# One tuned block kernel, one core: the recurrent cells' lead-in shortened and the order of work in the first three tiles re-dealt

## The chip, the core and the metric

The program runs on one core of a Trainium2 chip. The core has five instruction streams that run side by side and meet only through semaphores: TensorE (PE), VectorE (DVE), ScalarE (ACT), GpSimd (POOL) and SyncE (SP), which here only issues DMA transfers. The metric is the device time of one execution in microseconds (us), the median over runs. Lower is better.

## What is computed

One step of a diffusion backbone with a single layer, for 128 context tokens and 1024 latent tokens, model width 1024, all in float32. Cut to what matters:

```
x  : [128 context | 1024 latent] tokens, 1024 wide             9 tiles of 128 tokens
h  = modulate(rmsnorm(x));  z = h @ W_in                       project_in
m  = mlstm_mixer(z)          4 heads, forward and backward, chunked recurrence (C, n, m)
       context tokens start from C = 0;  latent ones from the cached C0
       h = num / max(|den|, exp(-m)),  C' = decay * C + sum(g k v^T)
a  = sink_attend(z)          8 heads, window of 128 neighbours + 128 cached keys
x += gate1 * [m || a] @ W_out
h2 = modulate(rmsnorm(x));  q = h2 @ w_q
(eidx, gates) = product-key top-16 of 16384, per token and for 8 heads
x += gate2 * sum_{128 picks} gates * gelu(h2 . U[eidx]) * V[eidx]
```

Results are the new x of all tokens, the context keys and values, and the context tile's final states of both directions (`new_c`, `new_m`).

## The kernel before, in words

The program first computes the conditioning vectors and `project_in` (about the first 430 us); these parts are the same in both versions. The rest is one block, `mix_and_experts`, with one program per engine.

**Pairs.** The last line of the reference is the bulk of it. Of each token's 128 experts two are handled at a time: one *pair* fetches two sets of 128 rows of 8 KB (`U` row and `V` row side by side, `fx_ring<-arg_uv,fx_eidx`, POOL, L1160), DVE makes the two dot products (L1946), ACT the gelu and the weights (L1626, L1630), and PE adds the weighted `V` rows into `fx_acc` (L1471, 8 matmuls). A tile has 64 pairs, r = 0 to 63. The ring has 8 buffers, so POOL fetches four pairs ahead: it issues the fetch of pair r+4 when PE has finished pair r. At r = 60 this fetch is the first of the next tile and also waits for that tile's `eidx` and `gates` (DVE, L1819 and L1830).

**What is woven in.** The other work of the layer stands between the pairs in steps. A *cell* is one direction of the recurrence for one tile (18 cells; cells 0 and 1 are the context tile's); it has three steps, called A, B and C here. A: ACT's column factors and PE's transposes (L1421, L1425), and DVE finishes the cell before (L1871 to L1882). B: PE multiplies with the state (`ml_c`, L1436) and makes the scores (L1440), ACT scales the first (`ml_num`, L1611). C: POOL masks the scores (L1200), DVE weights them (L1855), PE makes the new state's and the output's sums (L1449, L1456); ACT stores `ml_h`. The *mixer* of a tile has 15 steps (attention, norms, W_out at L1316). The *routing* of a tile has 51 steps (34 for its first half and 17 for its second): the query matmuls L1341, with w_q streamed in 512 KB chunks (`rt_wq`, two buffers) for the first three tiles and resident after that (`rt_w_q`), then top-k on DVE (L1718 to L1735) and the index arithmetic (L1789 to L1830).

**What sets the order.** `drive()` is run by every engine's program and weaves the same four sequences: per pair first `pair(t, r)`, then `pace(t, r)` routing steps, then `cells_in_pair(r)` cell steps (tile 0 alone, below `CELL_PAIRS`), then one mixer step if `due(t, r)`. Ahead of the pairs stand mixer(0), the first 34 steps of route(0) and 25 of the 57 cell steps: the lead-in. On each engine instructions run in exactly this order, so a step that waits also holds up the pair behind it. All mixers have to be done in tile 2, where w_q is loaded whole at r = `WQ_AT` and then stays.

**The lead-in on SP and POOL.** Behind cell 0 and again behind cell 1 SP stores the context state (`result_new_c`, `result_new_m`), waits for both stores to land, and loads `arg_c`, the cached state, into the same buffer `ml_c` (L1086 to L1089), before the next loads. The outputs `ml_h` of a cell go to memory (ACT, L1574) and come back as `at_mix` and `at_h_square` (SP, L1002 and L1003) to be added by POOL (L1139). DVE's program begins the block with `sink_negated` (L1957), which waits for two small transfers, `sink` and `mh_g`.

## Time and profile before

| | |
|---|---|
| median of 3 runs | 3743.84 us (3740.32 to 3746.13) |
| the profiled execution | 3733.24 us, span 3731.5 us |
| busy: PE, DVE | 2683.4 us (72%), 2458.7 us (66%) |
| busy: POOL, ACT | 1444.8 us (39%), 1003.4 us (27%) |
| DMA over the span | 1369.04 MB, mean 367 GB/s |
| first fetch issued / first pair's matmuls | 577.31 us / 597.36 us |
| longest part of the chain that ended last | DMA `fx_ring<-arg_uv,fx_eidx`, 34% |

No engine is busy through the span; the page's strip of the DMA engines' share is, from about 600 us on, and the table of stretches in the rows below says where it isn't. A stretch's row has the busy time of each engine, the granted PE clock as a share of full speed, the share of time in which the 16 DMA engines were at work (packets' times overlap a little, so a full stretch reads 1.00 to 1.02), and GB/s. A row of the timeline is one instruction or a run of like ones: start, duration, engine, line, operation, and in brackets how long its engine stood idle before it and what released it.

### The profile page before, as it was taken

How to read it: one execution, taken by the hardware profiler on the slowest of the kernel's cores; microseconds unless marked ns; L12 is line 12 of the kernel's file. 1: busy time of each engine (PE TensorE's matmuls, PEld its weight loads, DVE VectorE, ACT ScalarE, POOL GpSimd, SP SyncE). 2: the span in 40 equal slices, each digit the busy share in tenths (PEclk: the TensorE clock that was granted, in tenths of full speed). 3: DMA queues.
4: the chain of work that ended last, by engine and by line, in shares of the span. 5: the costliest groups of instructions: out<-in, count | busy, mean ns of one | idle time of the engine just before them, and what ended most of it. 6: DMA issues, size and time to landing. Idle time of an engine off the chain costs nothing.

```text
span 3731.5 us, 30884 instructions
## 1 busy us (share of the span) xinstructions
PE 2683.4 (72%) x9682; PEld 1041.3 (28%) x9682; DVE 2458.7 (66%) x5516; ACT 1003.4 (27%) x2707; POOL 1444.8 (39%) x1300
## 2 busy tenths in 40 slices
PE   7999885667878878867567657657656765765555
PEld 3455553333333434323112112112211211221111
DVE  3665447755776768656768676775867668586655
ACT  1232323343343344332122122212212121221111
POOL 0110114444344454443344444444444444444443
PEclk9999897879989998888688779788977977897777
DMA  7222548989899999999999999999999999999998
GB/s 295 98 98 86 189 140 335 357 349 411 343 414 406 416 377 408 370 395 412 379 427 426 426 421 427 419 425 422 414 427 418 427 416 425 423 421 427 413 427 367
DMA packets 225545, 1369.04 MB, mean 367 GB/s; under 512 B 25307, under 2 KB 36187, under 8 KB 76899
## 3 DMA queue, kind: packets, MB, share of 16 engines
q0 software_dynamic: 165888, 1208.03, 78.2%
q1 hardware_dynamic: 52000, 138.68, 10.0%
...
## 4 chain that ended last, share of the span: by engine, by line
DMA 38%; PE 21%; DVE 15%; POOL 5%; issue 5%; ACT 4%; SPq 0%; ACTq 0%; POOLq 0%; DVEq 0%
DMA fx_ring<-arg_uv,fx_eidx 34%; PE fx_acc L1471 12%; DVE fx_ring L1946 8%; POOL fx_ring L1160 5%; PE at_sP L1316 3%; ACT fx_weighted_pick L1630 2%; DMA rt_wq<-arg_w_q 2%; PE rt_qP L1341 1%; PE at_aP L1253 1%; DVE rt_rest L1809 1%; DVE rt_ab L1811 1%; DVE rt_rest L1807 1%; DMA rt_w_q<-arg_w_q 1%; ACT fx_gelu L1626 1%; PE at_sP L1237 1%
## 5 line engine op out<-in xcount | busy, mean ns | idle before, releaser
L1471 PE MATMUL fx_acc<-fx_ring,fx_weighted_pick 128*64 128x512 f32 x4608 | 1464.6, 769 | 874.9 <-ACT fx_weighted_pick L1630 846.1
L1160 POOL DMA_INDIRECT fx_ring<-arg_uv,fx_eidx x1152 | 1303.5, 1131 | 1804.1 <-PE fx_acc L1471 1513.5
L1946 DVE CUSTOM_DVE_ANT_0 fx_ring<-fx_ring,fx_h 128x1024 f32<-128x1024 f32 x1152 | 1413.2, 1240 | 721.4 <-DMA fx_ring<-arg_uv,fx_eidx 716.9
L1471 PEld LDWEIGHTS fx_acc<-fx_ring,fx_weighted_pick 128*64 128x64 f32 x4608 | 334.0, 162 | 1859.9 <-ACT fx_weighted_pick L1630 1313.2
L1626 ACT ACTIVATE fx_gelu<-fx_dot 128x2 f32<-128x2 f32 x576 | 117.2, 203 | 2041.4 <-DVE fx_dot L1946 2038.3
L424 PE MATMUL in_z<-w_in,in_hT 128*128 128x512 f32 (+1 forms) x864 | 352.0, 565 | 7.0 <-PEq L97 7.0
L1630 ACT ACTIVATE fx_weighted_pick<-fx_weighted_pick,fx_gelu 128x64 f32<-128x64 f32 x1152 | 338.3, 340 | 54.3 <-ACT fx_gelu L1626 0.7
L1341 PE MATMUL rt_qP<-rt_w_q,rt_h2T 128*128 128x512 f32 x384 | 193.6, 629 | 26.9 <-DMA rt_w_q<-arg_w_q 26.9
L424 PEld LDWEIGHTS in_z<-w_in,in_hT 128*128 128x128 f32 x864 | 163.6, 192 | 176.6 <-issue 171.3
L384 POOL COPY in_turned<-in_heads 128x320 f32<-128x320 f32 x9 | 9.1, 1010 | 320.4 <-DVE in_heads L579 320.4
L1316 PE MATMUL at_sP<-at_w_out,at_mixT 128*128 128x512 f32 x256 | 123.3, 626 | 0.0
L1341 PEld LDWEIGHTS rt_qP<-rt_w_q,rt_h2T 128*128 128x128 f32 x384 | 67.1, 194 | 155.2 <-issue 127.4
L1938 DVE TENSOR_TENSOR fx_weighted_pick<-fx_pick,fx_gates 128x512 f32<-128x512 f32 x144 | 101.0, 701 | 1.6
L1649 DVE CUSTOM_DVE_ANT_0 at_s<-at_sP,at_mask,at_sink_negated 128x512 f32<-128x512 f32 x64 | 47.0, 750 | 76.2 <-PE at_sP L1237 72.5
L1946 DVE DVE_READ_ACCUMULATOR2_ANT fx_dot<- 128x1 f32 x1152 | 94.9, 82 | 0.0
L1626 ACT ACT_TABLE_LOAD x71 | 91.1, 1283 | 1.3
L1341 PE MATMUL rt_qP<-rt_wq,rt_h2T 128*128 128x512 f32 x128 | 66.6, 646 | 22.2 <-DMA rt_wq<-arg_w_q 22.2
L631 DVE SCALAR_TENSOR_TENSOR in_ada_acc<-in_ada_w,silu,in_ada_acc 128x1024 f32<-128x1024 f32 x56 | 70.1, 1293 | 0.3
L1316 PEld LDWEIGHTS at_sP<-at_w_out,at_mixT 128*128 128x128 f32 x256 | 48.5, 200 | 75.7 <-issue 75.7
L1503 ACT ACTIVATE at_s<-at_s,at_negmax 128x512 f32<-128x512 f32 x64 | 45.9, 718 | 54.4 <-DVE at_negmax L1649 54.0
L1237 PE MATMUL at_sP<-att_kT,at_qT 64*128 64x384 f32 x128 | 58.4, 540 | 0.0
L1253 PE MATMUL at_aP<-att_v,at_pT 128*128 128x64 f32 x384 | 57.5, 289 | 0.0
...
## 6 DMA issues: line engine op xcount, KB each, us to landing
rt_wq<-arg_w_q SPq DMA_DIRECT2D x40, 512.0 KB, 7.8
fx_ring<-arg_uv,fx_eidx POOLq DMA_INDIRECT x1152, 12.4
in_ada_w<-arg_w_ada SPq DMA_DIRECT2D x32, 512.0 KB, 4.3
ml_qkT<-qkT_scratch SPq DMA_DIRECT2D x18, 512.0 KB, 6.3
...
w_in<-arg_w_in SPq DMA_DIRECT2D x16, 512.0 KB, 16.9
at_w_out<-arg_w_out SPq DMA_DIRECT2D x16, 512.0 KB, 13.0
rt_w_q<-arg_w_q SPq DMA_DIRECT2D x16, 512.0 KB, 25.7
```

Source lines behind the costliest of these rows:

```text
L424: mm = pe.matmul(zp[b % 3][:, 0:n], hT[par][:, k, :], g.w_in[:, k, c0:c0 + n], start=(k == 0), stop=(k == KD - 1))
L631: dve.scalar_tensor_tensor(ada_acc[cnd][:], ada_w[m % AW][:], g.silu[:, k, cnd:cnd + 1], ada_b[:] if k == 0 else ada_acc[cnd][:], ALU.mult ...
L1160: pool.indirect_dma_start(out=ring[j][:], out_offset=None, in_=io.uv, in_offset=bass.IndirectOffsetOnAxis(ap=eidx[t % 2][:, i:i + 1], axis=0),
L1237: pe.matmul(m.ST[h % 2][:, P:4 * P], lhs, g.akT[half, t * P:t * P + 3 * P], start=True, stop=True).then_inc(s_sc, 1)
L1253: mm = pe.matmul(aP[:, h * ADH:(h + 1) * ADH], m.pT[h % 2][:, j * P:(j + 1) * P], rhs, start=(j == 0), stop=(j == 3))
L1316: mm = pe.matmul(m.ST[half][:], m.mixT[:, j, :], m.w_out[:, j, half * 512:(half + 1) * 512], start=(j == 0), stop=(j == KD - 1))
L1341: mm = pe.matmul(banks[half][b][:], hq2T[:, k, :], w[:, b * 512:(b + 1) * 512], start=(k == 0), stop=(k == KD - 1))
L1471: mm = pe.matmul(acc[b][cg * TOKS:(cg + 1) * TOKS, :], wsel[:, i % (2 * FILL), :], ring[i % GROUP][:, D + b * 512:D + (b + 1) * 512], star ...
L1626: act.activation(gelu[:, sl], dot[:, sl], ACT.Gelu_apprx_tanh).then_inc(s_gelu, 1)
L1630: last = act.activation(wsel[:, i, :], wsel[:, i, :], ACT.Copy, scale=gelu[:, i:i + 1])
L1938: dve.tensor_tensor(wsel[:, lo:lo + FILL, :], pick[:].unsqueeze(1).to_broadcast([P, FILL, TOKS]), gates[t % 2][:, r * NC:r * NC + FILL].un ...
L1946: dve.tensor_tensor_reduce(out=ring[j][:, 0:D], in0=ring[j][:, 0:D], in1=h2r[t % 2][cg][:], scale=1.0, scalar=0.0, op0=ALU.mult, op1=ALU.a ...
```

## The change

**Lead-in.** The cached states are loaded up front, into two buffers that are free until the router starts (`rt_rest`, and the weighted-pick buffer), so that the context states' stores are no longer waited for. Cells 0 and 1 start from zero states: their multiplications with it, the scaling of the products and the clearing are dropped, and DVE copies in place of adding. Tile 0's two `ml_h` are added by POOL where they are, without a way through memory. `sink_negated` moves from DVE's head into mixer(0).

**Schedule.** In tile 0 the cell steps run on to r = 26 (one per pair, and two at r = 12, 15, 18, 21 and 24; before, two from r = 17 on); route(0)'s second half takes two of each three pairs up to r = 24 (before, each of the first 17); route(1) starts at r = 42 with two steps per pair up to r = 57 (before, at r = 40 with two in each third pair). Tile 1 takes a mixer step in every pair (before, in four of five), tile 2 has the remaining 30 (before 41), and w_q is loaded whole from r = 30 there (before 41), with route(3) one step per pair from r = 29 on (before, one or two from r = 40 on).

**ACT.** `drive` gets an argument `behind`; with it unset, which is how all five programs call it, cell steps follow their pair on every engine.

```
-    WQ_AT = 41
+    WQ_AT = 30
-    CELL_PAIRS = 25
+    CELL_PAIRS = 27
     def due(t, r):
         if t == 0:
-            return r >= CELL_PAIRS and (r < CELL_PAIRS + SUBS or r % 2 == 1)
-        if t == STREAMED - 1:
-            return r < WQ_AT
-        return r % 5 != 4
+            return r >= CELL_PAIRS and (r < CELL_PAIRS + SUBS or r % 2 == 0)
+        return r < WQ_AT if t == STREAMED - 1 else True
     def pace(t, r):
         if t == 0:
-            return int(r < 17) if r < CELL_PAIRS + SUBS else 1 + int(r % 3 == 0)
+            if r < CELL_PAIRS:
+                return int(r % 3 != 2 and r < 25)
+            return 0 if r < CELL_PAIRS + SUBS else 1 + int(r < 58)
         if t == STREAMED - 1:
-            return int(r < 17) if r < WQ_AT - 1 else 1 + r % 2
+            return int(r < 17) if r < WQ_AT - 1 else 1
         return 1
     def cells_in_pair(r):
-        return 1 if r < 17 else 2
+        return 2 if r >= CELL_PAIRS - 15 and r % 3 == CELL_PAIRS % 3 else 1
-    def drive(begin, pair, mixer, route, mlstm):
+    def drive(begin, pair, mixer, route, mlstm, behind=0):
...
+                if behind and t == 0 and 0 < r <= CELL_PAIRS:
+                    for _ in range(cells_in_pair(r - 1)):
+                        next(cells, None)
                 pair(t, r)
...
-                if t == 0 and r < CELL_PAIRS:
+                if not behind and t == 0 and r < CELL_PAIRS:
                     for _ in range(cells_in_pair(r)):
                         next(cells, None)
-                if t == 0 and r == CELL_PAIRS - 1:
-                    for _ in cells:
-                        pass
# SP
                         if u in (1, 2):
+                            sp.wait_ge(s_so[d], 16)
                             sp.wait_ge(s_cn, 4 * u)
                             sp.dma_start(io.new_c[d], cs[d][:]).then_inc(s_so[d], 16)
                             sp.dma_start(io.new_m[d], ...).then_inc(s_so[d], 16)
-                            sp.wait_ge(s_so[d], 32)
-                            sp.dma_start(cs[d][:], io.c0[d]).then_inc(s_so[d], 16)
                 load_cell(1)
+                for d in range(2):
+                    sp.dma_start(c0[d], io.c0[d]).then_inc(s_so[d], 16)
...
+                load_h(0)
# POOL, mixer(t), k == 4
-                            pool.wait_ge(s_hl, t * 32 + 32)
-                            c.link(pool.tensor_tensor(m.hs, m.hs, m.hq[:], ALU.add))
+                            if t:
+                                pool.wait_ge(s_hl, t * 32)
+                                c.link(pool.tensor_tensor(m.hs, m.hs, m.hq[:], ALU.add))
+                            else:
+                                pool.wait_ge(s_hd, 2)
+                                c.link(pool.tensor_tensor(m.hs, hd[0][:], hd[1][:], ALU.add))
# PE, step B
-                                mm = pe.matmul(R[p][:, j, 0:C1], qkT[d][:, h, :], cs[d][:, h, :], start=True, stop=True)
-                            mm.then_inc(s_i, 1)
+                                if t:
+                                    mm = pe.matmul(R[p][:, j, 0:C1], qkT[d][:, h, :], (c0[d] if t == 1 else cs[d])[:, h, :],
+                                                   start=True, stop=True)
+                            if t:
+                                mm.then_inc(s_i, 1)
# ACT, step B
-                        for p in range(2):
+                        for p in range(2 if u >= 2 else 0):
# DVE, mixer(0), k == 1
+                            dve.wait_ge(s_small, 32)
+                            ca.link(dve.tensor_scalar(nsink[:], sink[:], -1.0, None, ALU.mult))
# DVE, finish of a cell
-                            dve.scalar_tensor_tensor(cs[d][:, h, :], cs[d][:, h, :], kept(u, h), R[2 - p][:, j, 0:C1], ...)
+                            if u < 2:
+                                dve.tensor_copy(cs[d][:, h, :], R[2 - p][:, j, 0:C1]).then_inc(s_cn, 1)
+                            else:
+                                dve.scalar_tensor_tensor(cs[d][:, h, :], held_c[:, h, :], kept(u, h), R[2 - p][:, j, 0:C1], ...)
# DVE, head of the program
-                dve.wait_ge(s_small, 32)
-                dve.tensor_scalar(nsink[:], sink[:], -1.0, None, ALU.mult).then_inc(s_const, 1)
```

How the order changes on the engines that the prediction speaks of, at three places. (In these rows repeated instructions are counted as issued, half as many as a trace shows for a float32 matmul.)

SP in the lead-in, from the context state's first store on, before; `ml_qkT`, `ml_k` and `ml_v` are a cell's loads:

```order
L1086 DMA result_new_c<-ml_c 128x516
L1087 DMA result_new_m<-gate_max 4x1
L1089 DMA ml_c<-arg_c 128x516
L1073 DMA ml_qkT<-qkT_scratch 128x1024
L1074 DMA ml_k<-kv_scratch 128x512
L1075 DMA ml_v<-kv_scratch 128x4x128
L1086 DMA result_new_c<-ml_c 128x516
L1087 DMA result_new_m<-gate_max 4x1
L1089 DMA ml_c<-arg_c 128x516
L1002 DMA at_mix<-h_scratch 128x512
L1003 DMA at_h_square<-h_scratch 128x512
L1004 DMA at_sigmoid<-kv_scratch 128x512
```

The same place now:

```order
L1089 DMA result_new_c<-ml_c 128x516
L1090 DMA result_new_m<-gate_max 4x1
L1075 DMA ml_qkT<-qkT_scratch 128x1024
L1076 DMA ml_k<-kv_scratch 128x512
L1077 DMA ml_v<-kv_scratch 128x4x128
L1089 DMA result_new_c<-ml_c 128x516
L1090 DMA result_new_m<-gate_max 4x1
L1075 DMA ml_qkT<-qkT_scratch 128x1024
```

The loads of `arg_c` and of `h_scratch` are gone from between the cells' loads; the first stand at the program's head now (as `rt_rest<-arg_c` and `fx_weighted_pick<-arg_c`), where `at_sigmoid` went too.

PE in tile 0, pairs 17 to 19, before; L1471 heads each pair, `ml_` names are cells:

```order
L1471 MATMUL fx_acc<-fx_ring,fx_weighted_pick 64x512 x4
L1421 MATMUL rt_cP<-ident,ml_rfix 128x128
L1425 MATMUL at_sP<-gate_cum,sel 128x128 x4
L1436 MATMUL at_sP<-ml_c,ml_qkT 128x129 x2
L1436 MATMUL rt_qP<-ml_c,ml_qkT 128x129 x2
L1440 MATMUL at_sP<-ml_qkT 128x128 x4
L1471 MATMUL fx_acc<-fx_ring,fx_weighted_pick 64x512 x4
L1449 MATMUL rt_qP<-ml_v,ml_k 128x129 x2
L1456 MATMUL at_sP<-ml_v,ml_e 128x129 x2
L1449 MATMUL rt_qP<-ml_v,ml_k 128x129 x2
L1456 MATMUL at_sP<-ml_v,ml_e 128x129 x2
L1421 MATMUL rt_cP<-ident,ml_rfix 128x128
```

The same pairs 17 and 18 now, and the head of 19 (L1484 is the pair, L1461 and L1469 step C, L1430 and L1434 A, L1446 and L1452 B):

```order
L1484 MATMUL fx_acc<-fx_ring,fx_weighted_pick 64x512 x4
L1461 MATMUL rt_qP<-ml_v,ml_k 128x129 x2
L1469 MATMUL at_sP<-ml_v,ml_e 128x129 x2
L1461 MATMUL rt_qP<-ml_v,ml_k 128x129 x2
L1469 MATMUL at_sP<-ml_v,ml_e 128x129 x2
L1484 MATMUL fx_acc<-fx_ring,fx_weighted_pick 64x512 x4
L1430 MATMUL rt_cP<-ident,ml_rfix 128x128
L1434 MATMUL at_sP<-gate_cum,sel 128x128 x4
L1446 MATMUL at_sP<-ml_c,ml_qkT 128x129 x2
L1446 MATMUL rt_qP<-ml_c,ml_qkT 128x129 x2
L1452 MATMUL at_sP<-ml_qkT 128x128 x4
L1484 MATMUL fx_acc<-fx_ring,fx_weighted_pick 64x512 x4
```

Before, every pair here held two steps (A and B, then C and A); now pair 17 holds one (C), pair 18 two (A and B), pair 19 one.

DVE at the end of tile 0, the last pair (r = 63) and the head of tile 1, before; `fx_h_1` in a dot product says that it is tile 1's:

```order
L1811 TENSOR_REDUCE rt_ab<-rt_rest 128x64
L1807 TENSOR_TENSOR rt_rest<-rt_pos_partf,rt_iota 128x1024
L1809 TENSOR_TENSOR rt_rest<-rt_rest,rt_val 128x1024
L1811 TENSOR_REDUCE rt_ab<-rt_rest 128x64
L1819 SCALAR_TENSOR_TENSOR fx_eidx<-rt_ab 64x32 x4
L1823 TENSOR_REDUCE rt_gsum<-rt_gexp 128x4
L1824 RECIPROCAL rt_gsum<-rt_gsum 128x4
L1830 TENSOR_TENSOR fx_gates<-rt_gexp,rt_gsum 64x32 x4
L1938 TENSOR_TENSOR fx_weighted_pick<-fx_pick,fx_gates 128x512
L1946 ISA fx_ring,fx_dot<-fx_ring,fx_h_1_0 128x1024
```

Where the gates of tile 1 are made now, at r = 59, and the pair behind, still tile 0's:

```order
L1836 SCALAR_TENSOR_TENSOR fx_eidx<-rt_ab 64x32 x4
L1840 TENSOR_REDUCE rt_gsum<-rt_gexp 128x4
L1841 RECIPROCAL rt_gsum<-rt_gsum 128x4
L1847 TENSOR_TENSOR fx_gates<-rt_gexp,rt_gsum 64x32 x4
L1964 TENSOR_TENSOR fx_weighted_pick<-fx_pick,fx_gates 128x512
L1972 ISA fx_ring,fx_dot<-fx_ring,fx_h_0_0 128x1024
```

The last step of the routing's first half has moved from behind the tile's last dot products to behind those of pair 59, one pair ahead of the fetch that waits for it.

## Rows read from the trace of the kernel before

**Rows 1.** The page: DMA share in 40 slices of 93.3 us, and the gathers' queue.

```profile
DMA  7222548989899999999999999999999999999998
...
q0 software_dynamic: 165888, 1208.03, 78.2%
```

**Rows 2.** Busy time by stretches (us): engines, PE clock, DMA share, GB/s.

```profile
core 0: us, PE busy (x) PEld busy (x) DVE busy (x) ACT busy (x) POOL busy (x), PEclk, DMA share, GB/s
600.00:675.00 75.00, 51.95 (x260) 27.79 (x258) 58.58 (x177) 30.11 (x84) 38.77 (x40) 0.84 1.02 404
...
675.00:720.00 45.00, 31.02 (x153) 15.74 (x149) 34.55 (x68) 16.23 (x47) 20.93 (x23) 0.84 0.97 375
720.00:780.00 60.00, 37.76 (x193) 22.15 (x193) 33.90 (x73) 21.06 (x58) 24.90 (x26) 0.81 0.71 258
...
960.00:980.00 20.00, 14.43 (x86) 7.10 (x85) 14.09 (x48) 7.46 (x18) 4.07 (x4) 0.91 0.80 312
...
1010.00:1030.00 20.00, 17.25 (x68) 7.40 (x66) 13.38 (x27) 8.04 (x16) 3.49 (x4) 0.98 0.46 159
...
1310.00:1360.00 50.00, 37.22 (x191) 19.63 (x190) 38.09 (x74) 27.95 (x62) 27.61 (x22) 0.93 0.91 349
...
1500.00:1530.00 30.00, 24.34 (x114) 12.69 (x112) 24.38 (x48) 19.39 (x39) 13.47 (x12) 0.82 0.83 320
...
1765.00:1790.00 25.00, 14.79 (x63) 5.63 (x63) 22.86 (x50) 9.12 (x21) 7.10 (x7) 0.80 0.62 251
2000.00:2500.00 500.00, 314.60 (x1023) 86.35 (x1020) 357.33 (x823) 102.79 (x336) 221.21 (x198) 0.82 1.01 424
```

**Rows 3.** Timeline of POOL: cell 2, then the fetches that wait for routing.

```profile
458.61 1.04 POOL L1194 TENSOR_TENSOR ml_k<-ml_k,ml_cols 128x512 f32<-128x512 f32 x1 [12.23 <-DMA ml_v<-kv_scratch]
...
577.31 1.14 POOL L1160 DMA_INDIRECT fx_ring<-arg_uv,fx_eidx  x1 [61.05 <-DVE fx_gates L1830]
...
1025.59 0.94 POOL L1160 DMA_INDIRECT fx_ring<-arg_uv,fx_eidx  x1 [23.36 <-DVE fx_gates L1830]
...
1786.21 1.30 POOL L1160 DMA_INDIRECT fx_ring<-arg_uv,fx_eidx  x1 [15.07 <-DVE fx_gates L1830]
```

**Rows 4.** The chain that ended last, 425 to 480 us: start, us, what.

```profile
427.67 6.75 DMA at_mh_g_rt_ss<-arg_mh_g
...
461.53 5.09 DMA result_new_m<-gate_max
...
467.50 3.68 DMA at_h_square<-h_scratch
```

**Rows 5.** Timeline of PE in the lead-in, cell 2's first product.

```profile
461.98 1.20 PE L1436 MATMUL at_sP<-ml_c,ml_qkT 128*128 128x129 f32 x4 [5.14 <-DMA ml_c<-arg_c]
```

**Rows 6.** Timeline of PE, matmuls of pairs 12, 17 and 23 of tile 0.

```profile
673.72 3.68 PE L1471 MATMUL fx_acc<-fx_ring,fx_weighted_pick 128*64 128x512 f32 x8 [4.51 <-ACT fx_weighted_pick L1630]
...
708.02 1.94 PE L1471 MATMUL fx_acc<-fx_ring,fx_weighted_pick 128*64 128x512 f32 x8 [1.59 <-ACT fx_weighted_pick L1630]
...
770.33 1.94 PE L1471 MATMUL fx_acc<-fx_ring,fx_weighted_pick 128*64 128x512 f32 x8 [1.76 <-ACT fx_weighted_pick L1630]
```

**Rows 7.** Timeline of DVE: a cell's step C behind a pair's fetches.

```profile
735.21 0.69 DVE L1855 TENSOR_TENSOR ml_e<-at_sP,ml_e 128x512 f32<-128x512 f32 x1 [7.93 <-POOL ml_e L1200]
```

**Rows 8.** Timeline of PE: pair 57 of tile 0, with two query steps.

```profile
981.88 1.94 PE L1471 MATMUL fx_acc<-fx_ring,fx_weighted_pick 128*64 128x512 f32 x8
984.65 1.98 PE L1341 MATMUL rt_qP<-rt_wq,rt_h2T 128*128 128x512 f32 x4 [0.84 <-DMA rt_wq<-arg_w_q]
989.76 1.98 PE L1341 MATMUL rt_qP<-rt_wq,rt_h2T 128*128 128x512 f32 x4 [3.12 <-DMA rt_wq<-arg_w_q]
...
993.40 1.94 PE L1471 MATMUL fx_acc<-fx_ring,fx_weighted_pick 128*64 128x512 f32 x8
```

**Rows 9.** DMA issues: w_q chunks in 800 to 1010, then in 400 to 610 us.

```profile
rt_wq<-arg_w_q SPq DMA_DIRECT2D x15, 512.0 KB, 8.0
...
rt_wq<-arg_w_q SPq DMA_DIRECT2D x10, 512.0 KB, 5.4
```

More of the change, by code:

```diff
@@ L855, in mix_and_experts @@
         srest = flat[:, 0:4 * P].rearrange("p (h k) -> p h k", h=4)
+        early = [flat, wsel[:].rearrange("p s t -> p (s t)")]
+        c0 = [x[:, 0:MH * C1].rearrange("p (h n) -> p h n", h=MH) for x in early]
         qT = [qT0, sb("rt_qT1", [P, 4, P])]
@@ L1014, in mixer @@
                     for k in range(SUBS):
-                        if k == (3 if t == 0 else 0):
+                        if k == 0 and t:
                             load_h(t)
@@ L1127, in _ @@
                 store_y(TILES - 1)
+                for d in range(2):
+                    sp.wait_ge(s_so[d], 48)
                 sp.wait_ge(s_st, TILES * 16)
```

41 lines of the change are left out of this document (24 added, 17 removed).

## The prediction

> **What bounds the kernel now.** I read the page's strips first. From about 600 us on, the strip of the DMA engines' share is mostly 9, and the gathers' queue alone holds the 16 engines for 78.2% of the span [rows 1]. 1208.03 MB in 1152 gathers is 1.049 MB each, 2.097 MB for a pair's two. The row of the undisturbed tiles, 2000 to 2500 us, has a share of 1.01 at 424 GB/s while PE is busy for 315 of 500 us and DVE for 357 [rows 2]: there a pair costs 2.097 MB / 424 GB/s = 4.93 us, DMA decides, and no edit touches those tiles. So the change can only gain in two ways: the gathers start earlier, or stretches in which the DMA engines fall idle get shorter.
>
> The stretches come second [rows 2]. I count idle DMA as (1.01 - share) x width: 675 to 780 us, where two cell steps stand in each pair, 1.8 + 18.0 = 19.8 us; the join of tiles 0 and 1, 960 to 980 and 1010 to 1030 us, 4.2 + 11.0 = 15.2; tile 1, 1310 to 1360 us, 5.0; tile 2, 1500 to 1530 us, 5.4; the join of tiles 2 and 3, 1765 to 1790 us, 9.7. That is 55 us, the most that a better order could give. Third, the timeline of POOL says why the joins are idle: the next tile's first fetch waits 23.36 us for its gates at the one join, and 15.07 us at the other [rows 3].
>
> **The lead-in.** `sink_negated` at DVE's head waits for `mh_g`, which lands at 427.67 + 6.75 = 434.42 us [rows 4]; this wait goes. What is late next are the loads of cell 2: `ml_v` releases POOL at 458.61 us [rows 3], behind all that SP issued before, and two states and the sigmoid's input (0.79 MB, about 1.9 us at 424 GB/s) now lie ahead of them, so some 460.5 us. Before, PE began cell 2 at 461.98 us, released by `ml_c` [rows 5], which came only after the stores: -1.5 us. Behind it the second store's landing, 461.53 + 5.09 us, and the way of `ml_h` through memory, 3.68 us for its last piece [rows 4], leave mixer(0)'s path; the sum on POOL can follow the two cells directly. Of the 3.68 us I take 0.9, since cells 3 and 4 stand in the same order on PE and ACT. Sum -2.4. Ends: -0.5, if the loads slip by more than 1.9 us, and -5.2, if all of 3.68 comes on top. The dropped products, copies and clears are off this path, as the loads cover them; if they are not covered, dropping them is a gain inside the same end. The first fetch, at 577.31 us [rows 3], moves by this much, and all behind it. The argument `behind` is not passed by any engine, so ACT's order inside a pair is what it was: 0, and nothing stands behind the part of the change that speaks of ACT.
>
> **The cells in tile 0.** Before, pairs 12 to 16 with one step each took (708.02 - 673.72) / 5 = 6.9 us, and pairs 17 to 22 with two took (770.33 - 708.02) / 6 = 10.4 [rows 6]; the cost of a double pair is a chain, as where DVE stands for 7.93 us at a cell's step C because POOL's mask is queued behind two fetches [rows 7]. Fifteen pairs from r = 12 on, the last four at the DMA's pace, come to 5 x 6.9 + 6 x 10.4 + 4 x 4.93 = 116.6 us. Now they hold four doubles with work on all engines (r = 12, 15, 18, 21), nine with one step's work (r = 24 among them, whose second step is only DVE's finish) and two nearly empty ones: 4 x 10.4 + 9 x 6.9 + 2 x 4.93 = 113.6. That is -3. The first twelve pairs are full of DMA as it is (share 1.02 [rows 2]), so thinning route(0)'s steps there gives nothing. Ends: -18, if a lone double is fully covered by the four pairs of gathers that are queued ahead and the whole idle row goes, and +6, if each of nine singles still runs over by 0.7 us, because the steps of kind A and C have their waits in a single too. I take -3, nearer to the sum of measured periods.
>
> **The join of tiles 0 and 1.** The gates are made at r = 59 now, ahead of the fetch at r = 60. The wait of 23.36 us and with it the 15.2 us of idle DMA go. What replaces it: route(1)'s second query steps come two to a pair, in eight pairs (r = 45 to 48 and 52 to 55). Pair 57 of before had two: it took 993.40 - 981.88 = 11.5 us, and waited for both chunks of w_q, 0.84 and 3.12 us [rows 8], whose loads land 8.0 us after issue here, against 5.4 us in the lead-in with few gathers about [rows 9]. By bytes such a pair needs 4.93 + 2 x 0.524 MB / 424 GB/s = 7.4 us. Longer pairs eat the four pairs of fetches ahead, 20 us, and only beyond that does DMA fall idle. Four pairs in a row at 11.5 us eat 4 x 4.1 = 16 us, so the first four are covered, and the two groups have three pairs between them that refill little. I take 5 us of new idle: -10. Ends: -15 (no new idle) and +18 (eight times 11.5 - 7.4 = 4.1 us, 33 us, uncovered).
>
> Beside these rows, the 8.0 us to landing [rows 9], stands a rule of the Trainium skill, "DMA: Bandwidth & Descriptors", section "Queues, rings and completion order": a DMA engine takes turns between the queues that hold work, one packet from each. By it, as an estimate, a chunk of 0.524 MB that takes turns with the gathers would need 2 x 0.524 MB / 424 GB/s = 2.5 us, and no two-query pair would wait for its chunks. The row is three times longer, so I don't build on it; by it the term would be -15 and the sum 5 us lower, about 3722, and it is a part of the larger gain among the rivals.
>
> **Tiles 1 and 2, and the join behind them.** Tile 1 takes 64 mixer steps in place of 52. By the rows it has no idle DMA but 5.0 us at 1310 to 1360 us, where a pair's mixer step is an attention step; PE, DVE and ACT are each busy for under 40 of 50 us there, so more such pairs cost some waits, not an engine: I take +2, between -5 (that row closes) and +10 (it doubles and one more comes). Tile 2 loses eleven of 41 mixer steps: its 5.4 us shrink, -2 (-5 to 0). Loading w_q eleven pairs earlier moves the same 8.4 MB inside full stretches, 0. At the join of tiles 2 and 3 the gates are still made at r = 62, behind the fetch at r = 60, as before, with a step per pair ahead of it instead of two: of 9.7 us I take -1 (-4 to +2).
>
> **Sum.** -2.4 - 3 - 10 + 2 - 2 - 1 = -16.4 us. The profiled execution took 3733.24 us, its span of 3731.5 and 1.7 around it; less 16.4 that is 3716.8. It ran 10.6 us below the median of the runs shown, 3743.84; set against that median, the forecast is 3743.84 - 16.4 = 3727.4, rounded to 3727. The likeliest case's own range is 3716 to 3738.
>
> **Rivals.** Idle time that only moves: closing the join makes the pairs behind it start with the DMA full, and tile 1, now with a mixer step and a routing step in every pair, gives the gain back as small waits of 0.15 us in each of its 64 pairs, +10 in place of +2, while the cells' thinning comes to 0: -2.4 + 0 - 10 + 10 - 2 + 1 = -3.4, 3740. For it speaks the row at 1310 to 1360 us, where just this mixture already leaves DMA idle; against it that no engine is busy for over 80% of it.
>
> A larger gain: lone doubles are covered by the queued fetches, as the share of 1.02 up to 675 us suggests, the cells give -13, the join -15.2, tile 2 -5, and tile 1 nothing: -2.4 - 13 - 15.2 - 5 = -35.6, 3708. Against it: single pairs at 6.9 us don't win back the lead in fetches that a double of 10.4 us takes.
>
> Slower: the eight two-query pairs are bound by the chunks' landing, as pair 57 was, since two buffers can't run further ahead. The backlog is gone when the first group starts, because the attention steps stand there too. At 11.5 us each they lose 33 us and save 15.2: +18, with the other terms, -6.4, +11.4: 3755. It decides from the point where a two-query pair takes 7.4 + (15.2 + 6.4) / 8 = 10.1 us. Pair 57, the longest of its kind before, is above that; against it speaks that the landing time should fall to the 5.4 us of the lead-in once gathers thin out.
>
> **How the numbers follow.** The forecast 0.46, the idle that moves 0.24, the larger gain 0.16, slower 0.14. A measurement of this kernel can tell about 0.2% from no change, 7.5 us, so faster is below 3736.4 and slower above 3751.3. Faster: the forecast's case but for 0.03 of it, the larger gain, and 0.01 of the idle that moves, 0.43 + 0.16 + 0.01 = 0.60. Same: 0.03 + 0.23 = 0.26. Slower: 0.14. The range 3706 to 3750 leaves out half of the larger gain's case, 0.08, and most of the slower one, 0.12.
>
> **What would show it.** Right: no fetch of tile 1 waits for gates, and the DMA strip has no gap at the first join; the first fetch is issued about 2.4 us earlier; pairs 12 to 26 of tile 0 take about 114 us; the second join still shows a wait of some 14 us. Wrong: PE waits for `rt_wq` by some 4 us in each pair from 45 to 48 and 52 to 55, as in pair 57 of before, with DMA under 0.9 there; or the rows of tile 1 fall under a share of 1.0; or the first gather is not earlier.

## The result and the profile after

The changed kernel takes 3711.05 us (median of 4 runs, 3709.1 to 3713.84) where the kernel before took 3742.08 beside it (4 runs): a ratio of 0.9918, 95% interval 0.9901 to 0.9935. It is faster by 31 us; 16.4 us were forecast. Measured again on another chip it was 0.9941 (0.9922 to 0.9960), 20 us. The profiled execution took 3711.22 us, 22.0 less than that of before.

Nothing in tiles 3 to 8 changed: 2000 to 2500 us has the same 424 GB/s as in [rows 2]. So the 22 us are won ahead of tile 3, and one way of counting finds them: in a stretch that always has pairs to fetch, whatever is below those 424 GB/s is lost, width x (1 - GB/s / 424). Here are the stretches of busy time, with the same pairs in both kernels, in this order: tile 0's pairs 12 to 26, 27 to 44, 45 to 58; pair 59 to tile 1's pair 7; the rest of tile 1; tile 2's pairs 0 to 29 and 30 to 55; from there to tile 3's pair 3. The last two columns are the DMA share and GB/s. First the kernel before:

```profile
674.00:805.00 131.00, 80.36 (x372) 42.10 (x371) 74.26 (x155) 43.10 (x117) 48.98 (x52) 0.76 0.86 325
805.00:900.00 95.00, 77.21 (x324) 33.87 (x322) 60.23 (x110) 41.35 (x95) 49.62 (x41) 0.91 1.01 412
900.00:997.00 97.00, 75.58 (x367) 36.12 (x364) 61.05 (x153) 36.12 (x86) 36.83 (x33) 0.98 0.97 394
997.00:1083.00 86.00, 66.27 (x231) 26.55 (x232) 66.57 (x186) 26.01 (x64) 31.16 (x27) 0.84 0.88 358
1083.00:1415.00 332.00, 279.55 (x1134) 124.22 (x1135) 231.34 (x505) 132.91 (x309) 148.11 (x123) 0.90 0.99 404
1415.00:1589.00 174.00, 148.95 (x580) 67.33 (x578) 130.34 (x303) 71.82 (x165) 82.33 (x70) 0.86 0.97 386
1589.00:1753.00 164.00, 117.22 (x474) 47.19 (x476) 90.83 (x206) 45.89 (x121) 64.72 (x57) 0.86 1.00 402
1753.00:1818.00 65.00, 44.02 (x136) 12.89 (x132) 54.38 (x141) 15.43 (x45) 24.60 (x23) 0.71 0.86 354
```

and the changed one:

```profile
676.00:789.00 113.00, 74.55 (x359) 40.72 (x361) 79.97 (x181) 42.40 (x116) 51.71 (x54) 0.82 0.87 334
789.00:911.00 122.00, 93.11 (x338) 41.29 (x336) 62.26 (x117) 46.29 (x103) 49.28 (x41) 0.78 0.99 396
911.00:1032.00 121.00, 91.78 (x402) 44.02 (x400) 71.73 (x200) 41.88 (x95) 36.93 (x31) 0.90 0.84 317
1032.00:1100.00 68.00, 56.58 (x195) 21.62 (x196) 49.74 (x133) 20.02 (x53) 30.15 (x27) 0.86 1.00 408
1100.00:1422.00 322.00, 287.48 (x1256) 135.20 (x1252) 236.11 (x524) 148.99 (x331) 161.78 (x129) 0.96 1.01 418
1422.00:1587.00 165.00, 139.34 (x578) 62.30 (x578) 129.87 (x304) 74.62 (x167) 85.64 (x68) 0.92 1.01 416
1587.00:1732.00 145.00, 97.93 (x366) 33.18 (x366) 82.70 (x194) 30.63 (x96) 57.57 (x53) 0.88 1.01 425
1732.00:1798.00 66.00, 38.49 (x126) 11.46 (x128) 53.10 (x134) 15.21 (x45) 25.56 (x24) 0.77 0.92 385
```

| pairs | lost before, us | lost after | gain | forecast |
| --- | --- | --- | --- | --- |
| tile 0, 12 to 26 (cells) | 30.6 | 24.0 | 6.6 | 3 |
| 27 to 44 | 2.7 | 8.1 | -5.4 | 0 |
| 45 to 58 (two queries in a pair) | 6.9 | 30.5 | -23.6 | -5 |
| 59 to tile 1's 7 (the join) | 13.4 | 2.6 | 10.8 | 15 |
| tile 1, 8 to 63 | 15.7 | 4.6 | 11.1 | -2 |
| tile 2, 0 to 29 | 15.6 | 3.1 | 12.5 | 2, with the next |
| tile 2, 30 to 55 | 8.5 | -0.3 | 8.8 | |
| the join of tiles 2 and 3 | 10.7 | 6.1 | 4.6 | 1 |

The sum is 25.4 us; the first fetch comes 3.9 us later, which leaves 21.5 of the 22.0. The reader should see two things. The pairs with two query steps lost far more than was put down for them. And tiles 1 and 2, put down at nothing, brought 32 us: in [rows 2] only the worst 50 and 30 us of them had been read, and the rest of their loss stands in rows whose share is 0.97 to 1.0, too near to full for anyone to look twice.

The timeline of POOL after, at cell 2 and at the first fetches of tiles 0 and 3 (answering to [rows 3]); tile 1's first fetch waits for no gates:

```profile
461.49 1.04 POOL L1203 TENSOR_TENSOR ml_k<-ml_k,ml_cols 128x512 f32<-128x512 f32 x1 [16.69 <-DMA ml_v<-kv_scratch]
...
581.24 1.14 POOL L1170 DMA_INDIRECT fx_ring<-arg_uv,fx_eidx  x1 [61.94 <-DVE fx_gates L1847]
...
1765.50 1.30 POOL L1170 DMA_INDIRECT fx_ring<-arg_uv,fx_eidx  x1 [12.85 <-DVE fx_gates L1847]
```

The timeline of PE after, in pairs with two query steps, answers to [rows 8]: PE waits for the chunks of w_q in one pair after the other.

```profile
922.44 3.78 PE L1350 MATMUL rt_qP<-rt_wq,rt_h2T 128*128 128x512 f32 x4 [4.41 <-DMA rt_wq<-arg_w_q]
...
942.95 1.98 PE L1350 MATMUL rt_qP<-rt_wq,rt_h2T 128*128 128x512 f32 x4 [2.55 <-DMA rt_wq<-arg_w_q]
946.92 1.98 PE L1350 MATMUL rt_qP<-rt_wq,rt_h2T 128*128 128x512 f32 x4 [1.99 <-DMA rt_wq<-arg_w_q]
...
995.14 3.70 PE L1350 MATMUL rt_qP<-rt_wq,rt_h2T 128*128 128x512 f32 x8 [3.52 <-DMA rt_wq<-arg_w_q]
```

### The profile page after: what moved, and what is told of

Same layout as the page of the kernel before. It is cut to its first block, busy times and chain, and to the rows that moved or that the text cites. A ratio compares the mean times of both kernels' runs of the same rounds, so it can differ in the third digit from the quotient of the medians.

```text
span 3709.5 us, 30838 instructions
## 1 busy us (share of the span) xinstructions
PE 2654.0 (72%) x9666; PEld 1041.5 (28%) x9666; DVE 2448.3 (66%) x5516; ACT 1008.4 (27%) x2704; POOL 1449.9 (39%) x1298
## 4 chain that ended last, share of the span: by engine, by line
DMA 37%; PE 21%; DVE 14%; POOL 5%; issue 5%; ACT 5%; SPq 1%; ACTq 0%; POOLq 0%; DVEq 0%
DMA fx_ring<-arg_uv,fx_eidx 34%; PE fx_acc L1484 12%; DVE fx_ring L1972 7%; POOL fx_ring L1170 5%; PE at_sP L1325 3%; ACT fx_weighted_pick L1645 2%; PE rt_qP L1350 1%; PE at_aP L1262 1%; DVE rt_rest L1826 1%; DVE rt_ab L1828 1%; DVE rt_rest L1824 1%; DMA rt_wq<-arg_w_q 1%; DMA rt_w_q<-arg_w_q 1%; ACT fx_gelu L1641 1%; PE at_sP L1246 1%
## 5 line engine op out<-in xcount | busy, mean ns | idle before, releaser
L1484 PE MATMUL fx_acc<-fx_ring,fx_weighted_pick 128*64 128x512 f32 x4608 | 1436.3, 756 | 916.0 <-ACT fx_weighted_pick L1645 890.6
L1484 PEld LDWEIGHTS fx_acc<-fx_ring,fx_weighted_pick 128*64 128x64 f32 x4608 | 330.6, 160 | 1876.8 <-ACT fx_weighted_pick L1645 1348.3
L1350 PE MATMUL rt_qP<-rt_wq,rt_h2T 128*128 128x512 f32 x128 | 64.8, 637 | 15.6 <-DMA rt_wq<-arg_w_q 15.6
L1872 DVE TENSOR_TENSOR ml_e<-at_sP,ml_e 128x512 f32<-128x512 f32 x18 | 12.5, 692 | 82.1 <-POOL ml_e L1209 56.4
## 6 DMA issues: line engine op xcount, KB each, us to landing
ada_w<-arg_w_ada SPq DMA_DIRECT2D x8, 1024.0 KB, 13.4
```

The source lines that it names most:

```text
L1350: mm = pe.matmul(banks[half][b][:], hq2T[:, k, :], w[:, b * 512:(b + 1) * 512], start=(k == 0), stop=(k == KD - 1))
L1484: mm = pe.matmul(acc[b][cg * TOKS:(cg + 1) * TOKS, :], wsel[:, i % (2 * FILL), :], ring[i % GROUP][:, D + b * 512:D + (b + 1) * 512], star ...
```

## Experiments

Ratios are to the kernel before, run on the same chip, with 95% intervals. A "loss" is a stretch's lost DMA time. It is summed from the packets themselves here and in the expectations, which gives nearly what the GB/s give (3.6 us for tile 1 after, 4.6 by the table).

**Which part of the change.** `sched_only` is the kernel before with the new tables and `drive`, and with the old lead-in.

> The kernel before with the new order of steps in tiles 0 to 2 alone; its lead-in stays as it was. The changed kernel issued its first fetch at 581.24 us against 577.31 us before. Theory 1 (the new lead-in costs time, since TensorE has less to do there and its granted clock is lower, 0.73 against 0.79 from 430 to 500 us): the first fetch is back at about 577 us and the kernel is about 4 us faster than the changed one, near 3707 us. Theory 2 (the 4 us are the spread of one execution): no difference beyond 2 us, and the first fetch may lie anywhere from 576 to 582 us.

0.9942 (0.9922 to 0.9962), the same as the whole change measured again. The lead-in is worth nothing that shows: first fetches at 577.3, 578.9 and 579.9 us in three kernels with the old one, 575.5 to 581.2 with the new one.

`tiles12_before` is the changed kernel with tiles 1 and 2 dealt as before (w_q, and route(3) with it, one pair later).

```diff
-    WQ_AT = 30
+    WQ_AT = 42
-        return r < WQ_AT if t == STREAMED - 1 else True
+        return r < WQ_AT if t == STREAMED - 1 else r % 5 != 4
-            return int(r < 17) if r < WQ_AT - 1 else 1
+            return int(r < 17) if r < WQ_AT - 1 else 1 + r % 2
```

> The changed kernel with tiles 1 and 2 as before (mixer steps in four of five pairs of tile 1, 42 of them in tile 2, w_q whole from pair 42 on, route(3) from pair 41 on); lead-in and tile 0 stay changed. By the two traces tile 0 with its join cost 13 us more than before and tiles 1 and 2 gave 32 to 37 us. If so: 3738 to 3746 us, no faster than before. If the gain came from closing the join, as forecast: 3712 to 3720 us.

1.0003 (0.9989 to 1.0016). Without the new deal of tiles 1 and 2 there is no gain at all, so the new cells, the closed join and the crowded query pairs cancel.

`join_before` is the other half: only route(1)'s steps at the end of tile 0 are dealt as before.

```diff
-            return 0 if r < CELL_PAIRS + SUBS else 1 + int(r < 58)
+            return 0 if r < CELL_PAIRS + SUBS else 1 + int(r % 3 == 0)
```

> The changed kernel with tile 0's second routing half dealt as before (three pairs in one, two or one steps alternating by r % 3, not two in each pair up to 58). By the account of the two profiles the two-query pairs lose 24 us and the end of tile 0 gains 11 by the new deal, so the old one should be about 13 us faster than the changed kernel: ratio 0.988 to 0.990, lost time in pairs 45 to 59 under 12 us, POOL waiting 20 us or more for the gates at the first join. Rival, the lost time in the two-query pairs is covered by the gates that come earlier: 0.992, as the changed kernel.

0.9918 (0.9902 to 0.9934): no faster, the rival's number. Pairs 45 to 58 lost 11.2 us as I expected, but the end of tile 0 lost 24.7, more than the 13.1 of the kernel before, because POOL then waited 30.7 us for the gates: route(1) starts two pairs later than before. Inside the changed kernel the old deal and the new one can't be told apart; adding up stretches from two different kernels misled me.

`load_late` loads the resident w_q at tile 2's pair 41 and deals route(3) as before, with the mixers as changed.

> The changed kernel with the resident w_q loaded at pair 41 of tile 2 and the third routing's second half dealt one or two steps to a pair, both as before; the mixer steps stay as changed. In the kernel before PE waits 26.9 us for this load, in the changed one 8.4. Theory L, the earlier load is a part of the gain: the wait of some 25 us returns, pairs 30 to 55 of tile 2 lose 7 to 9 us again, the join about 5: 3723 where the changed kernel takes 3711, ratio 0.994 to 0.996. Rival, the load was hidden (as the forecast had it): 0.991 to 0.993, and tile 2 loses under 3 us there.

0.9942 (0.9922 to 0.9962), with no loss (-0.9 us) in pairs 30 to 55 and 9.9 us at the join. PE didn't wait for w_q at all, where the timeline of PE before has

```profile
1693.79 3.78 PE L1341 MATMUL rt_qP<-rt_w_q,rt_h2T 128*128 128x512 f32 x4 [26.91 <-DMA rt_w_q<-arg_w_q]
```

The ratio is theory L's, but it is also that of the changed kernel measured again (0.9941), and the rows of pairs 30 to 55 are the rival's, so the size stays open; what the rows exclude is that the load's time alone made that wait. With the mixers ended by pair 30 it was gone.

**Density or order.** The forecast had tile 1 as a matter of how many steps stand in it. The next two kernels pause tile 1's routing for eight pairs; the number of steps stays the same.

```diff
-        return 1
+        return int(not 17 <= r < 25)
```

> The changed kernel with route(2) paused in pairs 17 to 24 of tile 1, so that its index steps (28 to 33) fall on pairs 53 to 58, beside the attention steps (4 to 9) of a mixer; the number of steps in the tile is the same. Theory P (what steps meet decides): some 5 to 10 us of idle DMA appear in tile 1 from pair 50 on, and the kernel is 4 to 10 us slower than the changed one, 3715 to 3721 us. Theory D (how densely the mixers stand decides): no change, 3711 us within 3.

1.0001 (0.9987 to 1.0014). The pause alone takes back the whole gain, more than theory P had put down: 31 us in the traces (tile 1 loses 35.2 us where it lost 3.6), 22 us against `sched_only` on the same chip by the ratios.

> The kernel before with the same pause of route(2) in pairs 17 to 24 of tile 1; here it takes the index steps (28 to 33) off the attention steps (3 to 7) and puts them beside the W_out steps (10 to 14). Theory P: the idle DMA around 1310 to 1370 us of before, some 10 us, goes for the most part, and the kernel is 5 to 10 us faster than before, 3732 to 3737 us. Theory D: no change, 3742 us within 4.

0.9967 (0.9955 to 0.998): the same pause makes the kernel before faster, and its tile 1 loses 3.4 us where it lost 14.8. So in tile 1 it isn't density. It is which steps meet. In the changed kernel the steps that stream a chunk (6 to 13 and 20 to 27 of 34) fall between two mixers' loads: SP issues loads in pairs 18, 33 and 48, and the queries stand in pairs 23 to 30 and 37 to 44. With the pause both groups fall upon loads (queries in 31 to 38 and 45 to 52, loads in 34 and 49). In the kernel before one group did (loads in 41), and with its pause none does.

`index_late` pauses pairs 45 to 52 instead, where no query step stands.

> The changed kernel with a pause of route(2) in pairs 45 to 52 of tile 1, between its last query's work and its index steps: steps 28 to 33 stand at pairs 53 to 58, beside a mixer's steps 4 to 9, but all query steps stay where the changed kernel has them. The pause at pairs 17 to 24 moved both and cost 31 us of idle DMA in its trace. Theory I (index steps beside attention steps are what costs): about 10 us of it come back, as before lost around 1310 to 1370 us, so 0.25% slower than the changed kernel. Theory Q (the query steps cost, where their w_q chunks are queued beside a mixer's loads and its W_out steps): no loss here, within 3 us of the changed kernel, and PE waits for no chunk in tile 1.

0.9924 (0.9905 to 0.9942), and PE waits for no chunk in tile 1. Moving the index steps costs nothing that the ratio shows; the queries' place counts. The trace does lose 7.9 us in pairs 54 to 63 by GB/s, where the two traces of the changed kernel lose 2.8 and 4.7, so a smaller price of the index steps isn't excluded.

**Why a chunk comes late.** A mixer's loads and the chunks go through SP's one ring (q1), the gathers through q0. The DMA queues in the paused kernel, while chunks land (1356 to 1364 us) and while a mixer's loads do (1368 to 1372), as packets, MB and share of the 16 engines:

```profile
q0 software_dynamic: 285, 2.11, 64.0%
q1 hardware_dynamic: 305, 1.10, 35.5%
```

```profile
q0 software_dynamic: 184, 1.36, 80.4%
q1 hardware_dynamic: 187, 0.34, 22.2%
```

Both times the two queues moved about as many packets each, though a gather's packet, a row of 8 KB, is twice as large as a chunk's (4 KB) and four times as large as a load's (2 KB). As an estimate, a turn takes 16 x 4 us x (0.804 + 0.222) / 187 = 0.35 us, and 8 packets of each of three loads pass each engine: 8.4 us for 0.79 MB. A chunk queued behind them came 18.4 us after its issue, and PE waited:

```profile
1368.06 1.98 PE L1350 MATMUL rt_qP<-rt_wq,rt_h2T 128*128 128x512 f32 x4 [2.69 <-DMA rt_wq<-arg_w_q]
...
1381.09 3.78 PE L1350 MATMUL rt_qP<-rt_wq,rt_h2T 128*128 128x512 f32 x4 [5.52 <-DMA rt_wq<-arg_w_q]
```

In `phase_after_act`, `before_act` and `best_act` ACT issues those loads on its own queue:

```diff
+                        if k == 0 and t > 1:
+                            act.wait_ge(s_mT, t)
+                            act.dma_start(m.hs, g.h_dram[0, t]).then_inc(s_hl, 16)
+                            act.dma_start(m.hq[:], g.h_dram[1, t]).then_inc(s_hl, 16)
+                            act.dma_start(m.sg[:], g.kv_dram[t, :, 2 * MW:3 * MW]).then_inc(s_mo, 16)
```

> The changed kernel with the eight-pair pause in tile 1 (3735.7 us and 35.2 us of lost DMA time in tile 1 with the loads on SP's queue), and a mixer's three loads (h, its squares, the sigmoid) issued by ACT on its own queue for mixers 2 to 8. Theory Q, a chunk of the queries' weights waits in SP's ring behind 0.79 MB of a mixer's loads: they are no longer ahead of it, PE's wait for a chunk stays under 3 us, tile 1 loses under 15 us, and most of the 31 us comes back: ratio 0.993 to 0.996, about 3718 us where before takes 3740. Rival, the DMA engines simply have too many bytes in those pairs, whichever ring they are in: three queues take turns instead of two, the chunk is as late, ratio 0.999 to 1.001, and PE still waits over 5 us for a chunk.

0.9986 (0.9971 to 1.0001); PE's waits for chunks fell from 15.4 to 9.3 us, tile 1's loss to 28.1. The mechanism is there. Its price is small, 5.6 us by the two ratios, and their intervals overlap. Theory Q as the whole cause falls, as far as this edit tries it: it removed 6.1 of the 15.4 us.

> The kernel before with nothing changed but the queue of the mixer's loads (ACT's instead of SP's, mixers 2 to 8). It loses 14.8 us in tile 1 and 22.7 in tile 2 where queries and mixers meet. Theory Q: about half of that comes back, 10 to 18 us, ratio 0.995 to 0.997, with PE's waits for a chunk in tile 1 under 2 us in all (6.6 before). Rival, too many bytes: 0.999 to 1.001.

0.9982 (0.9968 to 0.9995): 7 us, less than expected; waits 4.5 us.

> The version with thinned-out query steps and the earlier third routing (ratio 0.9879), with the mixer's loads on ACT's queue. In it no query step meets a mixer's loads in tile 1, so theory Q expects nothing of it: 0.986 to 0.990. Rival, the loads cost the gathers their share wherever they are, and a third queue takes one more turn from them: 5 us or more slower than that version, 0.989 to 0.992.

0.9896 (0.9877 to 0.9915), not to be told from that version (0.9879, below). The number lies in both expected ranges, so it doesn't decide between theory Q and its rival.

Next the clock. In the pause PE idles between pairs, and after a wait its eight matmuls took 3.68 us, not 1.94, at the lower of the clock's two levels (1.2 GHz, not 2.4), as the timeline of PE in `phase_after` shows:

```profile
1183.50 3.68 PE L1484 MATMUL fx_acc<-fx_ring,fx_weighted_pick 128*64 128x512 f32 x8 [3.36 <-ACT fx_weighted_pick L1645]
```

`phase_fill` and `phase_act_fill` keep PE busy there:

```diff
-                        for j in range(4):
-                            mm = pe.transpose(m.ST[h % 2][:, j * P:(j + 1) * P], m.s[h % 2][:, j * P:(j + 1) * P], g.ident[:])
+                        for j in range(12 if t == 3 and h < 6 else 4):
+                            part = slice(j % 4 * P, (j % 4 + 1) * P)
+                            mm = pe.transpose(m.ST[h % 2][:, part], m.s[h % 2][:, part], g.ident[:])
```

> The changed kernel with the eight-pair pause in tile 1 (1.0001 of before, PE busy 300.9 us in pairs 8 to 63 of tile 1, idle 54.9; the changed kernel 287.9 and 34.7), and in three of the paused pairs (20, 22 and 24) each transpose of the scores done three times on PE, 6.5 us of work that nothing needs, so that PE no longer idles 2.9 to 3.4 us between the pairs. Theory C, the granted clock: PE's idle in the pause makes the clock fall, and the queries start with PE at half speed: PE's busy time there falls to about 295 although work was added, and 8 to 15 us come back: ratio 0.996 to 0.998. Rival, the clock follows and does not decide: the added work costs its 6.5 us or is hidden, ratio 1.000 to 1.002.

> The same with the mixers' loads on ACT's queue (without the added transposes: 0.9986, PE busy 305.0 us, idle 42.5). If the chunks' wait and the clock together make up the pause's loss, most of the 31 us is back: 0.993 to 0.996 and under 15 us of lost DMA time in tile 1. If the clock does not decide: 0.998 to 1.000.

0.9999 (0.9984 to 1.0014) and 0.9989 (0.9975 to 1.0003). In both the granted clock stayed at 1.00 from 1180 to 1200 us, where `phase_after` had 0.61 and 0.54 (`phase_after_act` 1.00 and 0.50), and the time didn't follow. The clock in the pause does not decide.

Last, the loads themselves: only an eighth of their columns (`light_after`, `light_phase`), or an eighth of their rows (`rows_phase`), for mixers 3 to 5. These kernels leave the rest of those loads out. The edit for h, and the same for the squares, the sigmoid and x:

```diff
-                        sp.dma_start(m.hs, g.h_dram[0, t]).then_inc(s_hl, 16)
+                        sp.dma_start(m.hs[:, 0:w], g.h_dram[0, t][:, 0:w]).then_inc(s_hl, 16)   # light: w = 64
+                        sp.dma_start(m.hs[0:n], g.h_dram[0, t][0:n]).then_inc(s_hl, 16)         # rows: n = 16
```

> The changed kernel with only an eighth of the columns loaded by a mixer's four loads (h, its squares, the sigmoid, x) for the three mixers 3 to 5; the rest of the columns keep older data, so this part is left out. Taken away: 3 x 1.31 MB x 7/8 = 3.4 MB, at 424 GB/s 8 us at most. It is the control of the next run. Both theories: 0 to 8 us faster than the changed kernel, ratio 0.990 to 0.992.

> The same edit with the eight-pair pause in tile 1 (with all the columns: 1.0001, PE waits 15.4 us for chunks, 35.2 us of DMA time lost in tile 1). Theory B, what costs is a mixer's loads and a chunk of the queries in the same pairs, in whichever queue they are: without their bytes PE waits under 4 us for chunks, tile 1 loses under 12 us, and the kernel is within 6 us of its control: 0.990 to 0.9935. Rival E, PE's own chain is too long where a query step meets an attention step or a W_out step, and PE alone sets the pace: tile 1 still loses 22 us or more, ratio 0.997 to 1.000.

0.9932 (0.9908 to 0.9955), no faster than the changed kernel, and 0.9984 (0.997 to 0.9997), 19 us behind its control by the ratios. The pages' rows for q1 (packets, MB), of `phase_after`, `light_phase` and `rows_phase`:

```profile
q1 hardware_dynamic: 51712, 138.15, 10.0%
```

```profile
q1 hardware_dynamic: 51712, 134.71, 9.8%
```

```profile
q1 hardware_dynamic: 50368, 134.71, 9.7%
```

The edit reaches one of the two meetings only. The loads in pair 34 are mixer 5's and were cut; those in pair 49 are mixer 6's, and the DMA issues list them with their whole 256 KB in all three kernels. So pair 34 is where to look. DMA issues around it: a chunk, two of the three loads behind it, and the next chunk behind these (the last number is us from issue to landing). First `phase_after` (1255.5 to 1258.5 and 1261 to 1263 us):

```profile
rt_wq<-arg_w_q SPq DMA_DIRECT2D x1, 512.0 KB, 10.4
at_mix<-h_scratch SPq DMA_DIRECT2D x1, 256.0 KB, 13.1
...
at_sigmoid<-kv_scratch SPq DMA_DIRECT2D x1, 256.0 KB, 18.2
...
rt_wq<-arg_w_q SPq DMA_DIRECT2D x1, 512.0 KB, 17.7
```

then `light_phase` (1238.5 to 1241 and 1244 to 1246 us), an eighth of the bytes in as many packets:

```profile
rt_wq<-arg_w_q SPq DMA_DIRECT2D x1, 512.0 KB, 9.2
at_mix<-h_scratch SPq DMA_DIRECT2D x1, 32.0 KB, 11.4
...
at_sigmoid<-kv_scratch SPq DMA_DIRECT2D x1, 32.0 KB, 15.4
...
rt_wq<-arg_w_q SPq DMA_DIRECT2D x1, 512.0 KB, 15.9
```

In `light_phase` the sigmoid, issued 1.5 us behind the first chunk, landed 1.5 + 15.4 - 9.2 = 7.7 us after it, where `phase_after` has 1.5 + 18.2 - 10.4 = 9.3. An eighth of the bytes brought little, and PE's waits in pairs 31 to 38 stayed (5.6 us, 5.8 with all the bytes). So at this meeting theory B, by bytes, falls. Over the tile PE still waited 15.2 us for chunks, 9.6 of it at the meeting that the edit doesn't reach, so this run couldn't try rival E.

> The kernel with the eight-pair pause again, and of mixers 3 to 5 only the first 16 of 128 rows of the four loads (h, its squares, the sigmoid, x; the other rows keep older data, so this part is left out): the same bytes as with an eighth of the columns, but an eighth of the packets. With an eighth of the columns nothing landed earlier (20.3 us for the sigmoid, 19.3 for the chunk behind it, against 20.4 and 18.4 with all of them). Theory Q by packets, each packet of the ring waits for one of the gathers: a chunk behind the loads lands in 8 to 11 us, PE waits under 4 us for chunks in tile 1 (15.2 before), and if these waits are what the pause costs, tile 1 loses under 16 us and the ratio is 0.992 to 0.995. Rival E, PE's own chain where query steps meet other steps: the waits go, but tile 1 still loses 22 us or more, 0.996 to 0.999.

The landing times that this text compares are those of pair 49, where nothing was cut. At pair 34 `rows_phase` has (1242 to 1244.5 and 1248 to 1250 us)

```profile
rt_wq<-arg_w_q SPq DMA_DIRECT2D x1, 512.0 KB, 12.2
at_mix<-h_scratch SPq DMA_DIRECT2D x1, 32.0 KB, 9.7
...
at_sigmoid<-kv_scratch SPq DMA_DIRECT2D x1, 32.0 KB, 12.9
...
rt_wq<-arg_w_q SPq DMA_DIRECT2D x1, 512.0 KB, 11.7
```

With an eighth of the packets the sigmoid landed 1.4 + 12.9 - 12.2 = 2.1 us after the chunk ahead of it, and the chunk behind came 11.7 us after its issue in place of 15.9. Bytes are the same as in `light_phase`: packets are what is waited for.

What that is worth stays open. The ratio is 0.9969 (0.9954 to 0.9984), 5.6 us from `light_phase`, with overlapping intervals. PE's waits for chunks fell from 15.2 to 7.4 us, but only from 5.6 to 3.7 where loads were cut. In pairs 45 to 52 they fell from 9.6 to 3.7 without the edit: the chunk behind mixer 6's loads landed 18.3 us after its issue there too, and PE came to it later because it worked at a lower clock. The stretches of `rows_phase`, then of `phase_after` at the same steps:

```profile
1348.00:1358.00 10.00, 9.54 (x30) 6.50 (x32) 0.83 (x3) 1.24 (x3) 0.26 (x1) 0.59 1.02 422
```

```profile
1368.00:1374.00 6.00, 5.94 (x30) 3.93 (x32) 1.02 (x3) 0.23 (x1) 0.00 (x0) 1.00 1.02 420
```

Tile 1 still lost 27.6 us, which is rival E's number, but with one meeting untouched that doesn't show rival E.

Where the pause's loss stands can be read by GB/s. Of the 31.4 us that `phase_after` loses more than the changed kernel in tile 1, 6.8 stand in pairs 31 to 39 and 6.8 in pairs 45 to 53, where chunks meet loads; 6.4 stand in pairs 8 to 30, 3.0 in 40 to 44 and 8.4 in 54 to 63. So more than half lies elsewhere and stays open. A candidate is PE's own chain: the timeline of PE in `phase_after` has pairs of a query step and a W_out step, 7.2 us apart, where 2.62 MB need 6.2 us at 424 GB/s,

```profile
1332.36 1.94 PE L1484 MATMUL fx_acc<-fx_ring,fx_weighted_pick 128*64 128x512 f32 x8
...
1339.57 1.94 PE L1484 MATMUL fx_acc<-fx_ring,fx_weighted_pick 128*64 128x512 f32 x8
```

but there are five of them with the pause and three without, and four in `phase_before`, which lost only 3.4 us; no run here made PE's own chain shorter.

**Versions that beat both.** `after_again` is the changed kernel once more, beside the two versions.

> The changed kernel once more, as the reference of the three others on the same chip: by the first measurement 0.9918 of before.

0.9941 (0.9922 to 0.9960), as above; pairs 45 to 58 lost 30.1 us, tile 1 5.2.

`thin_queries` deals route(1)'s steps at the end of tile 0 by a string: two steps in a pair where they are index steps, one and two by turns where they are query steps, so that the gates are ready at r = 61, and `thin_and_early` also deals three pairs of tile 2 two steps, so that route(3)'s gates are ready three pairs earlier.

```diff
-            return 0 if r < CELL_PAIRS + SUBS else 1 + int(r < 58)
+            return int('22212121222212121222'[r - CELL_PAIRS - SUBS]) if 0 <= r - CELL_PAIRS - SUBS < 20 else 0
-            return int(r < 17) if r < WQ_AT - 1 else 1
+            return int(r < 17) if r < WQ_AT - 1 else 1 + int(43 <= r < 46)
```

> The changed kernel with route(1)'s 34 steps in tile 0 dealt otherwise from pair 42 on: at most three query steps in two pairs, two steps in each pair without a query, and the gates ready in pair 61 in place of 59. If two query steps a pair are bound by the landing of the chunks, as the rival 'slower' of the prediction had it: the 30 us of DMA time lost in pairs 45 to 59 fall to about 10, the fetch at pair 60 waits some 5 us again, and the kernel is 10 to 18 us (0.3 to 0.5%) faster than the changed one. If the loss comes from the mixer steps that stand in the same pairs: it stays, and the kernel is 3 to 5 us slower for the late gates.

0.9892 (0.9874 to 0.991), 3702.19 us: pairs 45 to 58 lost 16.2 us, where the changed kernel lost 30 and about 10 were expected.

> The same, and in tile 2 two steps of route(3) in pairs 43 to 45, so that its gates are ready in pair 59 in place of 62. The DMA time lost at the join of tiles 2 and 3 was 5.8 us in the changed kernel: 4 to 6 us faster than the kernel with the thinned queries alone, and no fetch of tile 3 waits for its gates.

0.9879 (0.9859 to 0.9898), 3694.23 us, the fastest here, though the two intervals overlap. The stretch that closes the join of tiles 2 and 3 is full:

```profile
1720.00:1781.00 61.00, 36.41 (x106) 9.03 (x108) 47.10 (x107) 13.51 (x43) 26.21 (x25) 0.75 1.01 427
```

## Why the prediction came out as it did

Faster was right and the time lies in the range, but the gain was about twice the forecast's (31 us; 20 us when measured again), and its terms were right in few places. That the first measurement came nearest to the larger gain's 35.6 us is luck: that rival had it from the cells, the join and 5 us of tile 2, with nothing from tile 1.

The lead-in, -2.4: nothing came. Cell 2 on POOL began at 461.49 us, not at 460.5: its loads slipped 2.9 us behind what now lies ahead of them, more than the 1.9 that closed the gain, and the first fetch stayed within the spread of runs. That was the term's lower end. `behind` changed nothing, as said.

The cells, -3: 6.6 us came in their pairs and 5.4 went again in pairs 27 to 44. The periods were right (pairs 12 to 26 took 112.3 us, 113.6 were forecast); what they were compared with was not, since the 15 pairs of before took 131.6 us and not 116.6: I had let the last four run at the DMA's pace.

The join, -10: no fetch waits for gates, as said. The replacement was sized wrong. The pairs with two query steps lost 23.6 us, not 5, and the stretch behind gave 10.8, so by the two traces the term was +13 (against the old deal inside the changed kernel, `join_before`, it is nothing). The slower rival had this mechanism, and its 33 us, nearly right. It did not decide only because tiles 1 and 2 brought 32.

Tiles 1 and 2, +2 and -2: this is the step that failed, by 32 us in the two traces. The loss to be won was under-read: by the rows with gaps it was 5.0 and 5.4 us, by GB/s 15.7 and 24.1. And tile 1 was argued from density, more mixer steps mean more small waits, where what counts is which steps meet. An eight-pair pause moves the same number of steps; it costs the changed kernel 22 to 31 us, and it makes the one before 12 us faster. For tile 2 the direction was right and the size was not: it has fewer mixer steps now, pairs 30 to 55 lose nothing once the mixers are over by pair 30 (`load_late` too), and no run tells the number of steps from their meeting there. The 12.5 us of its pairs 0 to 29 were not tried by themselves, and traces with the same deal lose from 3.1 (the changed kernel) to 11.4 us (`index_late`) there. Loading w_q earlier was 0, as put down, within what `load_late` can tell.

The rule that I weighed beside [rows 9], turns packet by packet (the Trainium skill, "DMA: Bandwidth & Descriptors", section "Queues, rings and completion order"), agrees with the rows here, as the profile counts packets: 285 beside 305, 184 beside 187. I had turned it into bytes, half of the bandwidth for a chunk, 2.5 us. By packets, as an estimate from these rows, a chunk's 8 per engine take 8 x 16 x 8 us x (0.640 + 0.355) / 305 = 3.3 us, two queued chunks 6.7, near the 8.0 of [rows 9], and anything else ahead in the ring comes on top. Used so, it would have spoken for the slower rival's waits.

The join of tiles 2 and 3, -1: -4.6. POOL waits 12.85 us for gates, where some 14 were forecast and 15.07 stood before.
